# Half-length Fourier sums and sixteen gate tiles moved into the latent attention of the last layer

## The edit

Three things are changed.

- Fourier, both layers: the cosine and the sine term are computed for tokens 0 to 128 only, into separate halves of a PSUM bank. ScalarE copies the sine term to SBUF, and VectorE writes their sum to tokens 0 to 128 and, read backward, their difference to tokens 255 to 129. The sum is then rounded and split as before. In the merge the waits for the three branches stand at the first matmul that reads each.
- Last layer: the first 16 of the 24 gate tiles are computed within the latent attention, one in each of 16 steps, into one PSUM bank; ScalarE copies each to a buffer, ahead of its copy of the transposed probabilities. The outputs of the heads then have one PSUM bank instead of two. The weights come as units of two gates; in the merge, eight units of two branch tiles take the place of 16 units.
- Last layer: only the latent half of the residual is saved and reloaded, and the reload is issued after more weight loads.

```diff
-A_UK = [11, *range(14, 21)]
+A_UK = [[11, *range(14, 21)], [11, 14, 15, 17, 19, 21, 23, 25]]
+A_GATE = [16, 18, 20, 22, 24, 26, 27, 28]
+EARLY = 2 * len(A_GATE)
-HEAD_STEPS = dict(keys=(1, 1), queries=(2, 1), round=(3, 2), rope=(1, 1), keys_low=(2, 1), queries_low=(3, 1), split=(4, 2))
+HEAD_STEPS = dict(keys=(1, 1), queries=(2, 1), round=(3, 1), rope=(1, 1), keys_low=(2, 1), queries_low=(3, 1), split=(4, 1))
-        B_Y, B_OT = (0, 1, 4, 5), (B_O, 5)
+        B_Y, B_OT, B_GATE = (0, 1, 4, 5), ((B_O, 5), (5,)), B_O
+        def gate_at(l, t):
+            n = t - 1
+            return (att(l, A_GATE[n // 2]), n % 2, n) if l == DEPTH - 1 and 0 <= n < EARLY else None
 # SyncE
-                sp.dma_start(saved, x[:]).then_inc(x_saved, 16)
+                kept = slice(0, TOK) if l < DEPTH - 1 else LAT
+                sp.dma_start(saved[:, :, kept], x[:, :, kept]).then_inc(x_saved, 16)
-                load_units(M[("merge", l)]["u"], [("merge", (1024, 512))] * 6)
+                ahead = M[("merge", l)]["u"] + (6 if l < DEPTH - 1 else EARLY // 2 + 2)
+                load_range(att(l, A_UK[0][4]), ahead)
...
-                sp.dma_start(x[:], saved).then_inc(x_back, 16)
+                sp.dma_start(x[:, :, kept], saved[:, :, kept]).then_inc(x_back, 16)
 # TensorE, latent attention
+            def gate_piece(u, h, n):
+                if n >= 1:
+                    pe.wait_ge(gate_taken, n)
+                half(u, h)
+                feature_tile(u, h, ps[:, B_GATE, LAT], 0, DC, True, True, xnh, xnl, LAT).then_inc(half_used, 1)
...
+                    if gate_at(l, t) is not None:
+                        gate_piece(*gate_at(l, t))
                     if head_at(l, t) is not None:
                         mla_head(l, head_at(l, t))
 # TensorE, Fourier
-                        for tt in range(2):
-                            nc.tensor.matmul(ps[:, 6 + b, 0:SEQ], AB[:, b, tt, 0:P], DFT_C[:, tt, :],
-                                             start=(tt == 0), stop=False)
-                            ins = nc.tensor.matmul(ps[:, 6 + b, 0:SEQ], AB[:, b, tt, P:2 * P], DFT_S[:, tt, :],
-                                                   start=False, stop=(tt == 1))
+                        for n, table in enumerate((DFT_S, DFT_C)):
+                            for tt in range(2):
+                                ins = nc.tensor.matmul(ps[:, 6 + b, SEQ * n:SEQ * n + HALF], AB[:, b, tt, P * (1 - n):P * (2 - n)],
+                                                       table[:, tt, 0:HALF], start=(tt == 0), stop=(tt == 1))
 # TensorE, merge
-                pe.wait_ge(ydlo_ready, DIFF_HEADS * (l + 1))
-                pe.wait_ge(ymlo_ready, 4 * (l + 1))
-                pe.wait_ge(yf_ready, done["four"])
+                    if j == 0:
+                        pe.wait_ge(ydlo_ready, DIFF_HEADS * (l + 1))
+                    elif j == 1:
+                        pe.wait_ge(ymlo_ready, 4 * (l + 1))
+                    elif j == 2:
+                        pe.wait_ge(yf_ready, done["four"])
 # ScalarE, latent attention, after the exponentials of an item
+                    if gate_at(l, t - 1) is not None:
+                        u, h, n = gate_at(l, t - 1)
+                        used(u, h)
+                        nc.scalar.copy(early_gates[:, n, :], ps[:, B_GATE, LAT]).then_inc(gate_taken, 1)
...
+                    if gate_at(l, t - 1) is not None:
+                        u, h, _ = gate_at(l, t - 1)
+                        round_half(u + 2, h)
 # VectorE, Fourier
-                    nc.vector.tensor_tensor(YFl[:, g, sc_], ps[:, 6 + t % 2, 0:SEQ], YFh[:, g, sc_].bitcast(F32),
-                                            ALU.subtract).then_inc(yf_ready, 1)
+                        even, odd = ps[:, 6 + t % 2, SEQ:SEQ + HALF], Sin[:, t % 2, 0:HALF]
+                        nc.vector.tensor_tensor(Yf[:, t % 3, 0:HALF], even, odd, ALU.add)
+                        nc.vector.tensor_tensor(Yf[:, t % 3, SEQ - 1:HALF - 1:-1], even[:, 1:HALF - 1], odd[:, 1:HALF - 1],
+                                                ALU.subtract).then_inc(yf_summed, 1)
```

More of the change, by code:

```diff
@@ L50 @@
 F_HALVES = [12, 10]
+HALF = SEQ // 2 + 1
 MODT = N_MOD * DC
@@ L113, in unit_plan @@
         for kind, n, w in (("proj", 8, (1024, 1024)), ("kr", 1, (1024, 1024)), ("proj", 2, (1024, 1024)),
-                           ("uk", 1, (QC * P, KVC * P)), ("kvv", 2, (256, 256)),
-                           ("uk", MLA_HEADS - 1, (QC * P, KVC * P))):
+                           ("uk", 1, (QC * P, KVC * P)), ("kvv", 2, (256, 256))):
             add(kind, n, w, 0)
+        for h in range(1, MLA_HEADS):
+            add("uk", 1, (QC * P, KVC * P), 0)
+            if l == DEPTH - 1 and h >= 2:
+                add("gate", 1, (1024, 1024), 0)
+        early = EARLY if l == DEPTH - 1 else 0
+        add("gate", early // 2 and 2, (1024, 1024), 0)
         mark(("merge", l))
-        add("merge", DC * NB, (1024, 512))
+        add("br", early // 2, (512, 512))
+        add("merge", DC * NB - early, (1024, 512))
         c["g"] += DC * NB
@@ L156 @@
 MEANS = [2 * DIFF_HD, Q_RANK, KV_RANK]
-KINDS = ["up", "dn0", "dn1", "proj", "kr", "kvv", "uk", "merge", "wout"]
+KINDS = ["up", "dn0", "dn1", "proj", "kr", "kvv", "uk", "gate", "br", "merge", "wout"]
 def build(nc, A):
@@ L248, in build @@
         DFT_S = v(SD[:, 1536:2048], "p (t n) -> p t n", t=2)
+        Sin = v(SC[:, 0:2 * SEQ], "p (b n) -> p b n", b=2)
+        Yf = v(SC[:, 2 * SEQ:5 * SEQ], "p (b n) -> p b n", b=3)
         Qh, Ql, Kh, Kl = (v(R[:, a:a + 2048], "p (h n) -> p h n", h=4) for a in (0, 2048, 4096, 6144))
@@ L260, in build @@
         out_y = v(SC, "p (m n) -> p m n", m=DC)
+        early_gates = v(aw[:].rearrange("p a n -> p (a n)"), "p (j n) -> p j n", j=EARLY)
         raw_loaded = [sem(f"raw_loaded{k}") for k in range(RAW)]
@@ L322, in build @@
         turned_back = sem("turned_back")
+        gate_taken = sem("gate_taken")
+        early_ready = sem("early_ready")
         ymhi_ready = sem("ymhi_ready")
@@ L338, in build @@
         yf_done = sem("yf_done")
+        sin_taken = sem("sin_taken")
+        yf_summed = sem("yf_summed")
         yf_hi = sem("yf_hi")
@@ L434, in head_at, with merge_pieces @@
             return None
+        def gate_at(l, t):
+            n = t - 1
+            return (att(l, A_GATE[n // 2]), n % 2, n) if l == DEPTH - 1 and 0 <= n < EARLY else None
+        def merge_pieces(l):
+            m = M[("merge", l)]
+            if l < DEPTH - 1:
+                return [(m["u"] + j, m["q"] + j, None, j) for j in range(DC * NB)]
+            return ([(m["u"] + j // 2, m["q"] + j // 2, j % 2, j) for j in range(EARLY)]
+                    + [(m["u"] + j - EARLY // 2, m["q"] + j - EARLY // 2, None, j) for j in range(EARLY, DC * NB)])
         def step_at(l, t, step):
@@ L459, in load_units, with load_range @@
                     sp.dma_start(dst, src).then_inc(raw_loaded[slot], 16)
+            def load_range(u0, u1):
+                load_units(u0, [(kind, (QC * P,) * 2 if kind == "uk" else w) for kind, w in UNITS[u0:u1]])
             def load_ada(n):
@@ L506, in _ @@
                 sp.dma_start(SD[:, 1024:2048], A["dft"][:, 256:1280]).then_inc(tables_loaded, 16)
-                load_units(att(l, A_UK[4]), [("uk", (QC * P,) * 2)] * 4)
-                load_units(M[("merge", l)]["u"], [("merge", (1024, 512))] * 6)
+                ahead = M[("merge", l)]["u"] + (6 if l < DEPTH - 1 else EARLY // 2 + 2)
+                load_range(att(l, A_UK[0][4]), ahead)
                 sp.wait_ge(ymlo_ready, 4 * (l + 1))
                 sp.wait_ge(ab_done, fourier_jobs(l))
-                sp.dma_start(x[:], saved).then_inc(x_back, 16)
-                load_units(M[("merge", l)]["u"] + 6, [("merge", (1024, 512))] * (DC * NB - 6))
-                load_units(M[("wout", l)]["u"], [("wout", (512, 512))] * DC)
+                sp.dma_start(x[:, :, kept], saved[:, :, kept]).then_inc(x_back, 16)
+                load_range(ahead, M[("wout", l)]["u"] + DC)
                 load_ffn(l, 1)
@@ L930, in mla_head @@
             def mla_head(l, i):
-                u, b = att(l, A_UK[i]), 0 if i else B_KV
+                u, b = att(l, A_UK[l][i]), 0 if i else B_KV
                 if i >= 2:
@@ L966, in token_outputs @@
                     pe.wait_ge(wt_ready, a0 + t + 1)
-                    if t >= 2:
-                        pe.wait_ge(o_ready, done["pair"] + t - 1)
+                    banks = B_OT[l]
+                    if t >= len(banks):
+                        pe.wait_ge(o_ready, done["pair"] + t + 1 - len(banks))
                     for kc in range(nk // P):
-                        ins = nc.tensor.matmul(ps[:, B_OT[t % 2], 0:MLA_VD], WT4[:, t % 4, kc, :],
+                        ins = nc.tensor.matmul(ps[:, banks[t % len(banks)], 0:MLA_VD], WT4[:, t % 4, kc, :],
                                                Vt[:, kc, h * MLA_VD:(h + 1) * MLA_VD],
@@ L984, in mla_attention @@
```

(139 more changed lines are left out.)

9 lines of the change are left out of this document (4 added, 5 removed).

## What the kernel has to compute

```python
px = split_proj(modulate(rms_norm(x, norm_g[l, 1]), mx[3], mx[4]) @ w_in[l])
# px[0..2] differential attention, px[3..5] latent attention, px[6] Fourier, px[7] gates
yd_x = diff_out(od_x, diff_subln_g[l], lam_init)
om_x = sweep_query_blocks(lambda a, b: mla_attend(a, b, kn, kr, vm), (qnx, qrx))   # 8 heads
ym_x = merge_heads(om_x)
yf_x = fourier_mix(px[6])          # real part of fft2 over 256 tokens x 128 channels, 4 groups
g = sigmoid(px[7])                 # 3 gates of width 1024
merged = g[0] * (yd_x @ w_bd) + g[1] * (ym_x @ w_bm) + g[2] * (yf_x @ w_bf)
x = x + mx[5] * (merged @ w_o)
```

## Where the time went without the edit

| | |
|---|---|
| time, median of 3 runs | 2257.45 us (2257.26 to 2259.85) |
| profiled execution, its own time | 2260.39 us |
| its span in the profile | 2258.6 us |
| TensorE matmul (PE) busy | 2176.7 us, 96% |
| VectorE (DVE) busy | 1378.9 us, 61% |
| ScalarE (ACT) busy | 860.5 us, 38% |
| DMA moved | 306.25 MB |
| mean granted TensorE clock | 0.983 |

### One profiled run, no edit

The page is one execution under the profiler, slowest core; times in us unless marked ns, Lnnn a source line. Parts: engine busy times, 40 slices in busy tenths (PEclk is TensorE's granted clock), DMA queues, the critical chain, the costliest instruction groups (busy, mean ns, idle before and its releaser), DMA issues.

```text
span 2258.6 us, 30336 instructions
## 1 busy us (share of the span) xinstructions
PE 2176.7 (96%) x12156; PEld 1892.0 (84%) x12156; DVE 1378.9 (61%) x2328; ACT 860.5 (38%) x1464; POOL 67.9 (3%) x78
## 2 busy tenths in 40 slices
PE   6999999999999999999999999999999988998998
PEld 3887887987888888888888898888888877998998
DVE  5789885565562334567877556686646553556554
ACT  4321222545463223432222252222245553455443
POOL 0000001000000000100000100000010000000001
PEclk9999999999999999999999999999999997999999
DMA  7545543311112222334544323465333121544553
GB/s 276 206 163 182 195 172 126 132 65 41 59 64 81 97 98 80 112 131 140 177 165 159 122 96 140 144 219 195 132 122 127 53 79 43 207 161 174 172 198 117
DMA packets 73132, 306.25 MB, mean 136 GB/s; under 512 B 7456, under 2 KB 13472, under 8 KB 56992
## 3 DMA queue, kind: packets, MB, share of 16 engines
q1 hardware_dynamic: 53984, 236.95, 30.2%
q10 hardware_dynamic: 19008, 67.35, 8.3%
HBM read 299.03 MB, written 5.24 MB: 135 GB/s over the span
## 4 chain that ended last, share of the span: by engine, by line
PE 69%; DVE 3%; ACT 2%; issue 1%; DMA 1%; DVEq 0%; ACTq 0%
PE ps L535 20%; PE ps L536 20%; PE ps L537 20%; PE ps L970 1%; DVE w_lo L1642 1%; PE ps L844 1%; ACT w_hi L1114 1%; PE ps L1010 1%; DMA w_raw<-in_wout 1%; PE ps L821 0%; PE ps L959 0%; PE ps L1019 0%; PE ps L1021 0%; PE ps L852 0%; PE ps L824 0%
## 5 line engine op out<-in xcount | busy, mean ns | idle before, releaser
L535 PE MATMUL ps<-xn_hi,w_hi 128*128 128x512 f32 (+1 forms) x2336 | 822.0, 352 | 23.7 <-DVE xn_lo L1797 7.6
L1114 ACT CAST w_hi<-w_raw 128x1024 fp32r<-128x1024 f32 (+5 forms) x516 | 445.1, 871 | 1042.1 <-PE ps L537 705.2
L1642 DVE TENSOR_TENSOR w_lo<-w_raw,w_hi 128x1024 fp32r<-128x1024 f32 (+5 forms) x516 | 513.1, 1002 | 498.2 <-ACT w_hi L1114 496.1
L537 PE MATMUL ps<-xn_lo,w_hi 128*128 128x512 f32 (+1 forms) x2336 | 812.2, 348 | 0.0
L536 PE MATMUL ps<-xn_hi,w_lo 128*128 128x512 f32 (+1 forms) x2336 | 811.9, 348 | 0.0
L535 PEld LDWEIGHTS ps<-xn_hi,w_hi 128*128 128x128 f32 x2336 | 445.9, 191 | 85.0 <-issue 23.0
L537 PEld LDWEIGHTS ps<-xn_lo,w_hi 128*128 128x128 f32 x2336 | 445.7, 191 | 55.0
L536 PEld LDWEIGHTS ps<-xn_hi,w_lo 128*128 128x128 f32 x2336 | 446.0, 191 | 52.7
L535 PE MATMUL ps<-split_scratch,w_hi 128*128 128x512 f32 (+1 forms) x1036 | 364.0, 351 | 0.6 <-DVE split_scratch L2129 0.6
L536 PE MATMUL ps<-split_scratch,w_lo 128*128 128x512 f32 (+1 forms) x1036 | 361.1, 349 | 0.0
L537 PE MATMUL ps<-split_scratch,w_hi 128*128 128x512 f32 (+1 forms) x1036 | 360.8, 348 | 0.0
(11 more groups left out here) (174 smaller groups left out, 1609.4 us busy)
## 6 DMA issues: line engine op xcount, KB each, us to landing
w_raw<-in_up SPq DMA_DIRECT2D x88, 1024.0 KB, 4.8
ada_w<-in_ada ACTq DMA_DIRECT2D x128, 512.0 KB, 4.4
w_raw<-in_merge SPq DMA_DIRECT2D x48, 768.0 KB, 4.3
w_raw<-in_dn SPq DMA_DIRECT2D x32, 768.0 KB, 4.7
w_raw<-in_dn SPq DMA_DIRECT2D x32, 640.0 KB, 4.2
w_raw<-in_proj SPq DMA_DIRECT2D x20, 1024.0 KB, 4.8
w_raw<-in_wout SPq DMA_DIRECT2D x16, 512.0 KB, 3.6
w_raw<-in_uk SPq DMA_DIRECT2D x16, 384.0 KB, 3.5
```

The lines of the kernel that those rows point to most:

```text
L535: nc.tensor.matmul(out, w_hi, hi, start=first, stop=False)
L537: return nc.tensor.matmul(out, w_hi, lo, start=False, stop=last)
L1114: nc.scalar.copy(wh[:, u % 2, h, 0:w], raw[:, u % RAW, h, 0:w]).then_inc(hi_ready, 1)
L1642: nc.vector.tensor_tensor(wl[:, u % 2, h, 0:w], raw[:, u % RAW, h, 0:w], wh[:, u % 2, h, 0:w].bitcast(F32), ALU.subtract).then_inc(split_r ...
```

## On the chip

Change in run time: -1.0%.

The change takes the median from 2257.36 us (4 runs, 2256.87 to 2259.85) to 2232.62 us (4 runs, 2230.97 to 2235.39): 24.7 us less, ratio 0.9897, 95% interval 0.9876 to 0.9917. The profiled execution has a span of 2233.6 us, against 2258.6 us before, so the two profiles differ by 25.0 us and can be compared stage by stage.

A forecast was written before the change was run, and what follows sets the result against it. TensorE was taken to bound the last layer's merge but to idle in its attention, waiting for VectorE. Terms -43 + 22 - 12 - 1 = -34 us gave 2223 us, range 2205 to 2241 us.

The forecast's parts named there:

- Merge: Last layer's merge: 16 gate tiles (45 us) leave, branch pairs take 3.05 us instead of 2.84; about 43 us less.
- Fourier: Fourier parts of both layers: shorter second transform and the last layer's cold start, together minus 12 us.
- the moved waits: First layer's merge: gates no longer wait for the Fourier sums, minus 1 us.
- The 12 jobs: Fourier parts: 129 columns about halve the second transform, part lost to longer copies; 0.6 us saved per job.
- The slow clock at the start of the last layer's part: Start of the last layer's Fourier part: 5 us gained from its cold start, as TensorE keeps its clock.
- Attention: Last layer's latent attention: 5.75 us TensorE work an item, 92 us for 16, 96 us with waits; plus 22 us.
- The feared opposite case: Last layer's attention: single banks make each gate add 2.84 us and 1 us wait; plus 61 us, about 2262 us; slower 0.04.

## Looking back

### Why the prediction was right in the outcome and wrong in the split

The prediction said 2223 us, 34 us less; 2232.62 us were measured, 24.7 us less. Direction and range hold. Term by term:

- **Merge, -43 us predicted, -41.7 us measured.** A gate tile of 24 matmuls and the slower branch pairs were priced rightly: the 16 branch tiles took 27.2 us, 3.4 a pair where the prediction took 3.05 from the output projection; about 2 us of the 27.2 are a pause ahead of the first whole unit behind them, whose weights of 768 KB ScalarE waited for.
- **Fourier, -12 us and -1 us for the moved waits predicted, -14.6 us measured.** The sum came close, but its three terms did not, and their errors partly cancelled, which was luck. The 12 jobs gave 0.8 us each where 0.6 was taken, 9.7 us instead of 7.2: TensorE bound the stage, the second transform shrank by half, and the longer chain of copies cost nothing that shows. The slow clock at the start of the last layer's part, priced at 5 us, gave back 2.0. The moved waits, priced at 1 us in the first layer alone, gave 1.5 us there and 1.4 in the last. This split is read from the kernel with the gates moved and the old sums kept: its first layer's stage took 22.42 us instead of 23.94, the last layer's 11.19 instead of 14.62. That the gates bring the full clock there is not shown, for with the sums alone changed the part started at the full clock as well.
- **Attention, +22 us predicted, +32.0 us measured: the step that failed.** It said that TensorE would have 5.75 us of work an item at the full clock, 92 us, and about 4 us of waits, 96 us in all, because ScalarE and VectorE "stay near 4 us an item". The first number holds: 47.2 us of TensorE's own work (before, 73.7 us in all, less 13.2 us of waits and, as an estimate, 18% of 73.7 for a granted clock of 0.82, 13.3 us) and 384 matmuls of 0.12 us make 93.3 us. The waits were 7.7 us, a clock of 0.97 cost 3.2 us more by the same estimate, and 1.5 us stay unassigned: 105.7 us.

The waits were under-sized because ScalarE and VectorE were counted side by side, each with its own busy time, while they work one after the other. Busy they are as predicted, 52.6 and 56.0 us in 16 items, under 4 us an item. But in each step VectorE's subtraction for the next gate's low half (1.23 us) waits for ScalarE's cast of it (1.05 us); VectorE's maximum of the next scores stands behind that subtraction, and ScalarE's next exponential waits for the maximum. In 106 us VectorE is busy 56.0 us and waits 46.6 us for ScalarE, and ScalarE waits 31.0 us for VectorE.

The loop has a third link, the load of the gates' weights. A unit of two gates is loaded only when VectorE has done the last subtraction in its buffer, and ScalarE casts 4.8 us after that issue. In the middle of the attention the loads are issued at 1843.22, 1856.21, 1869.20 and 1882.20 us, so eight of the 16 steps run in rounds of 13.0 us for two gates. ScalarE waits 1.8 to 1.9 us for the load in each of these rounds, and only 0.6 to 0.8 us for TensorE, whose own work is 11.7 us a round by the estimate above (two sixteenths of the 93.3 us). There the loop sets the pace.

```profile
1856.21 0.33 SPq L488 DMA_DIRECT2D w_raw<-in_gate  x1
1861.04 1.05 ACT L1161 CAST w_hi<-w_raw 128x1024 fp32r<-128x1024 f32 x1 [1.89 <-DMA w_raw<-in_gate]
```

The other runs agree. With 16 of 24 matmuls taken out of every early gate, 31 us of TensorE's work, the attention fell only to 96.0 us, with rounds of 12.2 to 12.6 us; with VectorE's subtraction for those gates cut from 1024 columns to 8 as well, it fell to 84.3 us, with rounds of 10.3 us. With that cut alone it took 99.8 us, in rounds of 12.3 us, and ScalarE's waits for TensorE grew from 13 to 21 us. So the loop and TensorE's own work lie close together. For the first and last steps of the attention it is not settled which of the two ended each wait. No run moved the load ahead or gave the gates a further buffer, so what that link alone costs is not shown.

The Trainium skill, in "TensorE: Matmul & The Clock Gate" (section "Architectural detail: the array is 16× 32×32, not 1× 128×128"), states that ScalarE and VectorE take their instructions strictly in order. The trace agrees: the maximum at 1850.29 us came right behind a subtraction that had waited 4.29 us, though TensorE had finished the scores that it reads at about 1844 us.

```profile
1849.14 1.23 DVE L1711 TENSOR_TENSOR w_lo<-w_raw,w_hi 128x1024 fp32r<-128x1024 f32 x1 [4.29 <-ACT w_hi L1161]
1850.29 0.68 DVE L2071 TENSOR_REDUCE score_negmax<-ps 128x1 f32<-128x512 f32 x1
```

**The main cause of the measured 24.7 us** is two gains of like size. In the profiles of the whole change the two Fourier stages give 14.6 us, by shorter sums, moved waits and a regained clock, and attention and merge together give 9.7 us. Run apart, the shorter sums with the moved waits bring 16.1 us (interval of the ratio 0.9896 to 0.9953), and the moved gates, again with the moved waits, 13.1 us (0.9928 to 0.9965). The gates take 41.2 us out of the merge and put 32 us into the attention, and what they earn is the TensorE time that was lost there to waits and to the low clock, 13.2 and 13.3 us before, 7.7 and 3.2 us after. The prediction gave attention and merge 21 us; the 11.3 us that are missing there, less the little that the Fourier stages brought beyond their term, are the miss. That the smaller residual transfer gives nothing was not tested apart; all stages but these four differ by 0.7 us in sum.

That lost time was not a store from which any added work could draw. With 8 early gates, in pairs two steps apart, the attention grew by 22.9 us, as much as those gates' own matmuls, the clock was 0.88, the waits 14.6 us, and the kernel took 2247.31 us, more than the 2238.59 us with the new sums and no early gate at all. With a whole gate in every step TensorE kept more of its clock (0.97). The theory that the first gates would be free was formed after the result, and it fell. Why 8 gates earn nothing is open: that kernel also has one output bank instead of two, for which TensorE waited 8.0 us, and what the single bank costs was not measured by itself.

The feared opposite case, in which every gate would add its time and a wait to unchanged items (2262 us), did not come true for 16 gates. With 8 gates each one did add its own time, 22.9 us in all, but no wait on top.

### What to carry to other kernels

Work moved into a stage with idle time earns only the waits and clock that the stage regains: count them before and after, and do not expect half of the work to earn half of the gain: half of it, in other steps, regained nothing here. When a helper's work is split over two engines in order (cast on one, subtract on the other), price the two as one chain if each also waits for the other's main work, and add the load that the last of them releases; two busy shares of one half each and a load of 4.8 us were a full loop here. A stage that TensorE fills, like the Fourier part, pays back nearly all of the matmul time taken from it.

### What the runs showed of the hardware

The granted clock in the same attention, one profiled execution of each kernel: 0.82 before, 0.84 with the sums alone changed, 0.88 with 8 gates, 0.89 with 16 gates of 8 matmuls, 0.97 with 16 whole gates. It did not go by the amount of matmul work alone: the same 16 gates of 8 matmuls had 0.96 when a shorter subtraction cut the attention from 96.0 to 84.3 us and TensorE's named waits from 20.8 to 14.4 us. The two levels show in the kernel before: the stretch from 1828 to 1843 us had 1.00, 2.4 GHz, and the end of the attention with the start of the Fourier part, 1900 to 1904 us, had 0.50, 1.2 GHz. The Trainium skill, in "TensorE: Matmul & The Clock Gate" (section "HAM oscillation — how this bites in real kernels"), says that waits within a loop of matmuls can send the clock back to half, with one long wait in each turn as its example; the trace agrees that it fell, with 13.2 us of waits in the attention before, none longer than 2.6 us, and a granted clock of 0.82.

The unrounded float32 matmuls of the Fourier part gained from fewer columns almost in proportion: 8 records of 129 columns took about 0.9 us where 8 of 256 columns took 1.73 us, while the channel transform, left as it was, stayed at 0.86 us.
